# Two more places for late weight tiles, x's second tile split in halves, and the left output columns stored from ScalarE's queue

## The diff under test

Two raw places are added that lie over memory in use earlier: one over the transposed queries (with four more heads of memory beside them), free once VectorE has formed the last scaled queries (q_sc_ready 4), and one over the forget-gate buffer fgt1 with decay, free once TensorE has transposed the last keys (k_turned 8). The program that assigns tiles to places gets these two from steps V1,7 and wa,1 on. The second tile of x is loaded in two halves of 512 tokens, each split by itself, and TensorE's products with it run first for the chunks of one half and then for the other. The store of the left 384 output columns is issued by ScalarE's queue after it has computed them, not by SyncE's queue.

```diff
--- before.py
+++ after.py
@@ -175,21 +175,27 @@
 X_SLOT = RAW_SLOTS + len(LATE_RAW)
 
 
+QRY_SLOT, FGT_SLOT = X_SLOT + KC - X_APART, X_SLOT + KC - X_APART + 1
+EXTRA_RAW = {QRY_SLOT: ("V1", KC - 1), FGT_SLOT: ("wa", 1)}
+RAW_PLACES = X_SLOT + KC - X_APART + len(EXTRA_RAW)
+
+
 
 X0_CUTS = [0, 2 * P, 4 * P, T]
 X0_PARTS = len(X0_CUTS) - 1
-FIRST_SPLITS = [("w0", 0), ("x0", 0), ("x0", 1), ("x0", 2), ("w0", 1), ("x", 1), ("x", 2), ("w", 1), ("x", 3), ("x", 4), ("w", 2),
+FIRST_SPLITS = [("w0", 0), ("x0", 0), ("x0", 1), ("x0", 2), ("w0", 1), ("x1", 0), ("x1", 1), ("x", 2), ("w", 1), ("x", 3), ("x", 4), ("w", 2),
                 ("x", 5), ("x", 6), ("w", 3), ("x", 7)]
 FIRST = 4
-LOADS = [("w", 0), ("x", 0)] + [_l for _l in FIRST_SPLITS if _l[0] not in ("w0", "x0")] + [("w", _t) for _t in range(FIRST, N_TILES)]
+LOADS = [("w", 0), ("x", 0), ("x", 1)] + [_l for _l in FIRST_SPLITS if _l[0] in "wx"] + [("w", _t) for _t in range(FIRST, N_TILES)]
 STREAM = FIRST_SPLITS + [("w", _t) for _t in range(FIRST, N_TILES)]
 
 
-def place(wanted, slots, late):
+def place(wanted, slots, late, extra={}):
 
 
     free_at = {s: (-1, s) for s in range(slots)}
     free_at.update({s: (STEPS.index(("V1", 2 * tile + 1)), s) for s, tile in late.items()})
+    free_at.update({s: (STEPS.index(step), s) for s, step in extra.items()})
     before, had, placed = {}, {}, {}
     for load in wanted:
         kind, t = load
@@ -199,15 +205,20 @@
         begin, end = (0, t / KC) if kind == "x" else (FROM_STEP[t], TO_STEP[t])
         s = min(free_at, key=lambda s: free_at[s])
         assert free_at[s][0] < max(begin, 1), (load, s)
-        had[s] = had.get(s, 0) + (load not in (("x", 0), ("w", 0)))
+        had[s] = had.get(s, 0) + (load not in (("x", 0), ("x", 1), ("w", 0)))
         placed[load] = (s, before.get(s), had[s])
         before[s] = load
         free_at[s] = (end, s)
     return placed
 
 
-RAW_PLACE = place(LOADS, RAW_SLOTS, LATE_RAW)
+RAW_PLACE = place(LOADS, RAW_SLOTS, LATE_RAW, EXTRA_RAW)
 HI_PLACE = place([load for load in LOADS if load[0] == "w"], HI_SLOTS, LATE_HI)
+
+
+def x_parts(k):
+
+    return X0_PARTS + 2 * min(k, 1) + max(k - 1, 0)
 
 
 def raw_slot(t):
@@ -323,7 +334,9 @@
 
 
         (gate_b,) = overlay(("gate_b", [P, D], F32))
-        fgt = [sb(f"fgt{i}", [P, T]) for i in range(2)]
+        fgt = [sb("fgt0", [P, T])]
+        at_fgt, at_fgt_r = overlay(("at_fgt", [P, D], F32)) + overlay(("at_fgt_r", [P, D], F32R))
+        fgt.append(sb("fgt1", [P, T]))
         decay = sb("decay", [P, 1 + PAST])
 
         (ya_gated,) = overlay(("ya_gated", [P, D], F32))
@@ -331,6 +344,9 @@
         (final_g,) = overlay(("final_g", [P, D], F32))
         f_own = sb("f_own", [P, HEADS, P])
         state = sb("state", [P, HB, P])
+        at_qry, at_qry_r = overlay(("at_qry", [P, D], F32)) + overlay(("at_qry_r", [P, D], F32R))
+        raw += [at_qry, at_fgt]
+        low += [None] * (KC - X_APART) + [at_qry_r, at_fgt_r]
         qry = sb("qry", [P, HEADS, P])
         (ones_r,) = overlay(("ones_r", [P, P], F32R))
         s_gate = sb("s_gate", [P, D])
@@ -352,8 +368,9 @@
         ps_b = ctx.enter_context(nc.psum_tensor("ps_b", [P, 2 * H], F32))
 
 
-        raw_loaded = [sem(f"raw_loaded{i}") for i in range(X_SLOT + KC - X_APART)]
+        raw_loaded = [sem(f"raw_loaded{i}") for i in range(RAW_PLACES)]
         x0_loaded = [sem(f"x0_loaded{i}") for i in range(X0_PARTS)]
+        x1_loaded = [sem("x1_loaded0"), sem("x1_loaded1")]
         w0_loaded = [sem("w0_loaded0"), sem("w0_loaded1")]
         vec_loaded, ln_loaded, late_loaded, out_stored = (
             sem("vec_loaded"), sem("ln_loaded"), sem("late_loaded"), sem("out_stored"))
@@ -463,6 +480,9 @@
                 if kind == "x0":
                     sp.dma_start(part(raw[RAW_PLACE["x", 0][0]], t), part(x_t[:, 0, :], t)).then_inc(x0_loaded[t], 16)
                     continue
+                if kind == "x1":
+                    sp.dma_start(halved(raw[RAW_PLACE["x", 1][0]], t), halved(x_t[:, 1, :], t)).then_inc(x1_loaded[t], 16)
+                    continue
                 if kind == "w0":
                     sp.dma_start(halved(raw[raw_slot(0)], t), halved(w_stream[0], t)).then_inc(w0_loaded[t], 16)
                     continue
@@ -470,18 +490,22 @@
                 if before and before[0] == "x":
 
                     sp.wait_ge(sq_ready, before[1] + 1)
-                    sp.wait_ge(h_lo_ready, before[1] + X0_PARTS)
+                    sp.wait_ge(h_lo_ready, x_parts(before[1]))
                 elif before:
 
                     sp.wait_ge(tiles_done, DONE[before[1]])
                 elif slot in LATE_RAW:
 
                     sp.wait_ge(tiles_done, done("V1", LATE_RAW[slot]))
+                elif slot == QRY_SLOT:
+
+                    sp.wait_ge(q_sc_ready, 4)
+                elif slot == FGT_SLOT:
+
+                    sp.wait_ge(k_turned, HEADS)
                 sp.dma_start(raw[slot][:], x_t[:, t, :] if kind == "x" else w_stream[t]).then_inc(raw_loaded[slot], 16)
             sp.wait_ge(right_ready, 1)
             sp.dma_start(out[:, LEFT:D], gained[:, LEFT:D]).then_inc(out_stored, 16)
-            sp.wait_ge(left_ready, 1)
-            sp.dma_start(out[:, 0:LEFT], gained[:, 0:LEFT]).then_inc(out_stored, 16)
             sp.wait_ge(out_stored, 32)
 
 
@@ -559,6 +583,12 @@
                 nc.scalar.activation(part(h_hi[:, 0, :], b), part(raw[RAW_PLACE["x", 0][0]], b), ACT.Copy,
                                      scale=vecs[:, V_MIX, 0:1]).then_inc(h_hi_ready, 1)
 
+            def split_x1_half(b):
+
+                act.wait_ge(x1_loaded[b], 16)
+                nc.scalar.activation(halved(h_hi[:, 1, :], b), halved(raw[RAW_PLACE["x", 1][0]], b), ACT.Copy,
+                                     scale=vecs[:, V_MIX, 1:2]).then_inc(h_hi_ready, 1)
+
             def split_x(k):
 
                 slot, _before, count = RAW_PLACE["x", k]
@@ -585,7 +615,7 @@
                 else:
 
                     act.wait_ge(sq_ready, KC)
-                    act.wait_ge(h_lo_ready, KC - 1 + X0_PARTS)
+                    act.wait_ge(h_lo_ready, x_parts(KC - 1))
                 for c in READ_ACT[half]:
                     wait_ended(act, half, c)
                     if half == 0 and c == 0:
@@ -697,12 +727,16 @@
                 elif kind == "x0":
                     act.wait_ge(vec_loaded, 16)
                     split_x0(t)
+                elif kind == "x1":
+                    split_x1_half(t)
+                    if t:
+                        square_x(0)
                 elif kind == "x":
                     split_x(t)
                     square_x(t - 1)
                 else:
                     split_hi(t)
-                if (kind, t) == ("x", 1):
+                if (kind, t) == ("x1", 1):
                     act.wait_ge(lb_step, 2)
                     nc.scalar.activation(lb_tmp[:, 1:3, :], lb_tmp[:, 1:3, :], ACT.Exp).then_inc(lb_exp, 1)
             square_x(KC - 1)
@@ -824,6 +858,8 @@
             act.wait_ge(x2_gained, 1)
             nc.scalar.activation(gained[:, 0:LEFT], gained[:, 0:LEFT], ACT.Copy, scale=small_r[:, 1:2]
                                  ).then_inc(left_ready, 1)
+            act.wait_ge(left_ready, 1)
+            act.dma_start(out[:, 0:LEFT], gained[:, 0:LEFT]).then_inc(out_stored, 16)
 
 
         @block.vector
@@ -847,9 +883,16 @@
                                                scalar=vecs[:, V_MIX, 0:1], in1=f32(part(h_hi[:, 0, :], b)),
                                                op0=ALU.mult, op1=ALU.subtract).then_inc(h_lo_ready, 1)
 
+            def split_x1_half(b):
+
+                dve.wait_ge(h_hi_ready, X0_PARTS + b + 1)
+                nc.vector.scalar_tensor_tensor(out=halved(h_lo[:, 1, :], b), in0=halved(raw[RAW_PLACE["x", 1][0]], b),
+                                               scalar=vecs[:, V_MIX, 1:2], in1=f32(halved(h_hi[:, 1, :], b)),
+                                               op0=ALU.mult, op1=ALU.subtract).then_inc(h_lo_ready, 1)
+
             def split_x(k):
 
-                dve.wait_ge(h_hi_ready, k + X0_PARTS)
+                dve.wait_ge(h_hi_ready, x_parts(k))
                 nc.vector.scalar_tensor_tensor(out=h_lo[:, k, :], in0=raw[RAW_PLACE["x", k][0]][:],
                                                scalar=vecs[:, V_MIX, k:k + 1], in1=f32(h_hi[:, k, :]),
                                                op0=ALU.mult, op1=ALU.subtract).then_inc(h_lo_ready, 1)
@@ -898,7 +941,7 @@
                     dve.wait_ge(a_turned, 1)
                 else:
                     dve.wait_ge(sq_ready, KC)
-                    dve.wait_ge(h_lo_ready, KC - 1 + X0_PARTS)
+                    dve.wait_ge(h_lo_ready, x_parts(KC - 1))
                 for c in READ_DVE[half]:
                     wait_ended(dve, half, c)
                     nc.vector.tensor_copy(values[:, c, :], v_bank(c)).then_inc(v_read_dve, 1)
@@ -1376,10 +1421,9 @@
                 else:
```

(23 more changed lines are left out.)

## What the kernel has to compute

```python
h = rms_norm(x)                                   # x: 1024 x 1024 float32
u, v, q, f, i, g, ga, gb = split(h @ w_in)        # w_in: 1024 x 8192
a   = gelu(u) * (spatial @ layer_norm(gelu(v)) + b)
y_a = a @ w_branch_a
o   = hgrn2_chunkwise(q, f, i)                    # S_t = diag(f_t) S_(t-1) + (1 - f_t)^T i_t ; o_t = S_t^T q_t
y_b = (head_norm(o) * silu(g)) @ w_branch_b
x   = x + (sigmoid(ga) * y_a + sigmoid(gb) * y_b) @ w_out
x   = x + (silu(r @ w_gate) * (r @ w_up)) @ w_down     # r = rms_norm(x), inner width 2816
out = rms_norm(x)
```

## Where the time went without the edit

| | |
|---|---|
| time, median of 3 runs | 416.99 us (416.47 to 418.53) |
| time of the profiled execution | 418.78 us |
| span of its slowest core (core 4) | 417.1 us |
| spans of cores 0 to 7 | 414.2, 413.1, 412.9, 415.6, 417.1, 414.6, 413.8, 416.5 us |
| busy on core 4: PE, DVE, ACT | 97%, 73%, 59% of the span |
| idle on TensorE before x's second tile: cores 4, 7, 3, 0 | 1.6, 1.2, 1.2, 2.2 us |
| idle on TensorE late, 360 to 382 us: cores 4, 7, 3, 0 | 2.67, 2.12, 0.76, 0.02 us |
| DMA, core 4, 360 to 382 us | share 1.00, 332 GB/s |
| core 4, last steps: left columns computed; their store issued | 413.86; 414.15 us |

### One profiled run, no edit

One profiled execution on the slowest core, in us unless ns is written; L12 is line 12 of the kernel. 1 busy time (PEld: TensorE's weight loads), 2 busy tenths in 40 slices (PEclk: granted clock), 3 DMA queues, 4 the chain that ended last, 5 costly groups with the idle time before them and its releaser, 6 DMA issues.

```text
span 417.1 us, 5031 instructions; the slowest of 8 cores (412.9 to 417.1 us)
## 1 busy us (share of the span) xinstructions
PE 404.8 (97%) x1930; PEld 336.8 (81%) x1930; DVE 305.9 (73%) x334; ACT 244.1 (59%) x277; POOL 8.7 (2%) x24
## 2 busy tenths in 40 slices
PE   8899999999999999999999999999999999998993
PEld 7688888888888888888888888898788888876882
DVE  3697356776869937789798445275889998688794
ACT  4893233445477826686644334435879877577762
POOL 2000002100000001000000000001000000000000
PEclk9999999999999999999999999999999999999999
DMA  6992116567568538776655164697999999999931
GB/s 162 303 315 79 50 52 152 175 185 221 187 202 225 169 95 199 258 221 195 201 195 152 52 185 144 182 300 197 338 317 325 334 335 331 304 335 334 344 131 50
DMA packets 25143, 88.96 MB, mean 213 GB/s; under 512 B 2976, under 2 KB 3360, under 8 KB 25120
## 3 DMA queue, kind: packets, MB, share of 16 engines
q1 hardware_dynamic: 24048, 85.47, 64.7%
q0 software_dynamic: 928, 3.15, 3.4%
q10 hardware_dynamic: 144, 0.02, 0.0%
HBM read 88.10 MB, written 0.53 MB: 213 GB/s over the span
## 4 chain that ended last, share of the span: by engine, by line
PE 90%; DMA 6%; ACT 1%; issue 1%; SPq 1%; DVE 0%; DVEq 0%
PE proj L1529 14%; PE proj L1531 14%; PE proj L1534 14%; PE proj L1475 6%; PE proj L1477 6%; PE proj L1481 6%; DMA late_raw<-w_stream 4%; PE proj L1392 3%; PE proj L1396 3%; PE proj L1393 3%; PE ps_b L1579 3%; DMA raw<-x_t 2%; PE ps_a L1396 2%; PE ps_a L1392 2%; PE ps_b L1396 2%; PE ps_b L1392 2%
## 5 line engine op out<-in xcount | busy, mean ns | idle before, releaser
L549 ACT CAST w_hi<-raw 128x1024 fp32r<-128x1024 f32 x79 | 82.4, 1048 | 84.1 <-PE proj L1534 43.0
L835 DVE TENSOR_TENSOR w_lo<-raw,w_hi 128x1024 fp32r<-128x1024 f32 x79 | 95.7, 1220 | 40.5 <-ACT w_hi L549 40.1
L835 DVE TENSOR_TENSOR late_split<-late_raw,late_split 128x1024 fp32r<-128x1024 f32 x31 | 37.3, 1217 | 3.6 <-ACT late_split L549 3.6
L1475 PE MATMUL proj<-h_hi,w_hi 128*128 128x512 f32 x112 | 35.4, 397 | 0.0
L549 ACT CAST late_split<-late_raw 128x1024 fp32r<-128x1024 f32 x31 | 32.3, 1051 | 5.3 <-DMA late_raw<-w_stream 5.2
L1477 PE MATMUL proj<-h_lo,w_hi 128*128 128x512 f32 x112 | 34.5, 390 | 0.0
L1481 PE MATMUL proj<-h_hi,w_lo 128*128 128x512 f32 x112 | 34.5, 389 | 0.0
L1529 PE MATMUL proj<-w_hi,h_hi 128*128 128x512 f32 x96 | 30.0, 393 | 0.0
L1534 PE MATMUL proj<-w_lo,h_hi 128*128 128x512 f32 x96 | 29.6, 389 | 0.0
L1531 PE MATMUL proj<-w_hi,h_lo 128*128 128x512 f32 x96 | 29.6, 389 | 0.0
L835 DVE TENSOR_TENSOR w_lo<-raw,late_split 128x1024 fp32r<-128x1024 f32 x23 | 27.8, 1215 | 0.0
(11 more groups left out here) (310 smaller groups left out, 807.2 us busy)
## 6 DMA issues: line engine op xcount, KB each, us to landing
raw<-w_stream SPq DMA_DIRECT2D x102, 512.0 KB, 5.4
late_raw<-w_stream SPq DMA_DIRECT2D x51, 512.0 KB, 11.1
x_apart<-x_t SPq DMA_DIRECT2D x4, 512.0 KB, 13.2
raw<-x_t SPq DMA_DIRECT2D x3, 512.0 KB, 10.1
raw<-w_stream SPq DMA_DIRECT2D x2, 256.0 KB, 4.8
spatial<-w_spatial POOLq DMA_DIRECT2D x1, 512.0 KB, 6.2
hgrn_g<-rows POOLq DMA_DIRECT2D x1, 512.0 KB, 8.8
mixed<-rows POOLq DMA_DIRECT2D x1, 512.0 KB, 7.1
```

Source lines behind the costliest of these rows:

```text
L549: nc.scalar.copy(w_hi[h][:], raw[slot][:]).then_inc(w_hi_ready, 1)
L835: nc.vector.tensor_tensor(lo[:], src[:], f32(hi[:]), ALU.subtract).then_inc(w_lo_ready, 1)
L1475: nc.tensor.matmul(halved(out, b), hi, halved(h_hi[:, k, :], b), start=(k == 0), stop=False)
```

## Expected

TensorE, busy 97% of the span, was taken to bound the kernel. On core 4, 417.1 - 2.7 - 0.9 - 0.25 = 413.3; the slowest core falls 3.4 us, the median 2.6 us, giving 414.4 us, range 413.0 to 416.0.

## Measured

Run time went down by 0.58%.

The changed kernel took 415.64 us in the median of its runs against 417.53 us for the kernel before, timed beside it. The ratio is 0.9942 with a 95% interval of 0.9926 to 0.9958: 0.58% or 2.4 us faster. In some executions the cores of one die, or of both, ran at a clearly lower granted clock throughout; the medians include these executions while the ratios and means in this document leave them out, which is why the gain is 2.4 us and not 1.9. The profiled execution took 414.83 us (before 418.78); its slowest core is core 6 with a span of 413.1 us, and all eight lie between 410.8 and 413.1 us (before 412.9 to 417.1).

What follows compares the result with a forecast made beforehand.

Steps and rivals of the forecast that it cites:

- the term for the start: Start, x's second tile: the 1.59 us wait nearly all goes, part returns as a wait for w_lo, about 0.9 us stays.
- the one for the late waits: Weight tiles near 368 and 378 us: two more tiles give 3.2 us lead; waits of 2.7, 2.1, 0.8 us vanish.
- the one for the tail: End of the kernel: the left store can be issued at 413.9 and not 414.15, gaining at most 0.25 us.
- the step from there to 2.6 us for the median: Whole kernel: the profiled execution, 3.4 us faster, was slower than the median run, which must hold smaller waits; 2.6 us taken.
- The way to no gain: Start and late stretch: x's halves land no earlier, the late lead melts, 417.5 us; chance of within 0.5% was 0.30.
- the 0.4 us of the forecast: Start, w_lo: its chain still starts with the landing of x's whole second tile and moves up only 0.4 us.

## Looking back

### Why the prediction was right, and which of its steps missed

The forecast was 414.4 us, 2.6 us below the 416.99 us it started from, in a range of 413.0 to 416.0. Measured were 415.64 us, and 2.4 us less than the kernel before in runs beside it (ratio 0.9942, interval 0.9926 to 0.9958). The direction and the size held. Of the sum behind them, the term for the start was right, the one for the late waits too strong, the one for the tail wrong, and the clock was left out. Part of the close agreement is luck: the terms gave 3.4 us for the profiled execution, and the step from there to 2.6 us for the median had no measured term behind it. In the profiled executions the slowest core fell by 4.0 us (417.1 to 413.1).

**The main cause.** TensorE bounds the kernel, and the change shortens its waits in two places: for x's second tile at the start, and for weight tiles near 370 us, where the DMA engines are full. In the profiled executions TensorE's idle time fell by 1.0 us at the start (1.66 to 0.69 us in the mean over the cores) and by 1.2 us late (1.22 to 0.00), 2.2 us of the 2.5 by which the mean span fell; where the other 0.3 us come from was not found. In the three sets of runs with the whole change the mean core (the mean of all cores' spans) took 412.2 to 412.3 us; where the spans of the kernel before were taken beside it, those were 413.5 and 413.0 us. On one chip the places alone brought the mean core 0.34 us, the halves alone 0.38 us, and the whole change 0.82 us. On another the halves undone cost 0.84 us of 1.22; on a further one the places alone brought 1.28 us and the halves alone 0.47. So neither part is the cause by itself, and their shares differ from chip to chip; that the waits themselves differ by chip is the likely reason, but there are too few profiles to show it. The time counts the slowest of eight cores, mostly one where either wait was long: with the halves undone the ratio was 0.9991 and with all of the change 0.9948, on the same chip. The way to no gain that the forecast had named, halves that land no earlier and a lead that melts, did not come about: ScalarE began to round the first half 1.8 us sooner than the whole tile before (10.1 against 11.9 us in the mean over the cores). The forecast had also called the DMA engines shared by eight cores; the share in these rows is that of each core's own 16.

**Late waits: the mechanism was right, "they vanish" was too strong.** The forecast was that two more tiles would be loaded in a hole of the DMA engines behind V1 (the unit that frees the late places), and that this lead of 3.2 us exceeds waits of up to 2.7 us. Both places came free in time (loads issued at 269.2 and 271.8 us on core 6), the DMA engines' idle time between 264 and 292 us fell from 7.9 to 4.9 us in the mean over the cores, and the profiled execution has no late wait on any core. With two places fewer than before, that idle time was 10.1 us, each core waited 2.8 to 3.8 us late and the time rose by 0.89% (0.53 to 1.25), which shows that the lead sets the wait. But with the places alone one core in eight still waited 1.0 us and another 0.4; with places and halves, and weight tile 1 split early, one core waited 1.2 us and another 0.4; and in one execution with places and no halves a core waited 2.7 us late. The waits of a single profile were taken as the largest to be met; they vary by a microsecond or two from core to core and from execution to execution, and the lead must cover the unlucky one.

**Start: right, with the wait where it was forecast.** The forecast was that TensorE would start x's second tile without a wait, that the lo part of the next weight tile (w_lo) would then be late, since its chain still begins with the landing of x's whole second tile, and that 0.9 us of gain would remain. In the profiled executions the second tile's products started 1.5 us sooner in the mean over the cores (11.68 against 13.18 us) and those with w_lo 1.1 us sooner (18.04 against 19.18), behind waits for w_lo of up to 1.0 us on four of the eight cores. The chain moved up by more than the 0.4 us of the forecast: VectorE began to form w_lo 0.8 us sooner in the mean (16.73 against 17.49 us). It differs by core: on core 6, which had that longest wait, the products with w_lo started no sooner at all (18.95 us both times). Undoing the halves alone cost the mean core 0.84 us. With weight tile 1 split ahead of the square of x's second tile, the wait for w_lo was 0.2 us or less on all cores: the order of work on ScalarE and VectorE made it.

**Tail: the term of up to 0.25 us was worth nothing.** The forecast was that the store of the left columns, issued by ScalarE's queue and not by SyncE's, would start up to 0.25 us sooner and the kernel end so much sooner. It did start 0.26 us sooner behind the computation. But it took 2.6 to 2.9 us from issue to landing and not 2.3 to 2.5, and from the last step of the norm to the end the mean over the eight cores was 3.88 us before and after. The two stores overlap more and end no sooner. This is read from the two traces; no run changed the store alone. The Trainium skill, DMA: Bandwidth & Descriptors, section "Issuing engines are not separate DMA queues", says that DMAs from different engines run on the same 16 DMA engines and interleave, and that issuing from several saves only the time to initiate them. The trace agrees: the store began 0.26 us sooner, and nothing ended sooner.

**What the sum left out: the clock behind a wait.** Every wait was priced at its length. In the executions where one was long, TensorE's granted clock fell behind it to 0.50, the lower of its two levels (1.2 GHz), which cost 1.7 us more at the start of one core (with the halves undone) and 3.2 us more late on another (with two places fewer). Outside the profiled executions only the mean clock over the span is known. Of the kernel before, 16, 9 and 6% of cores on three chips had one of 0.994 or less; of the whole change, 2 of 256 cores in three sets of runs. These cores are the slow ones: on the chip with 16% they took 417.1 us and the others 414.4. That a spell behind a wait is what lowers their mean clock was seen in few profiles and is likely for the rest. How much of the 2.4 us is clock was not separated over all executions; in the profiled executions of the kernels before and after no core lost clock in either stretch, and the shorter waits alone make 2.2 us.

### What to carry to other kernels

Before a stretch in which the DMA engines are full, look for the last hole in their share and count what fits into it: buffers over memory that has just come free turn such a hole into lead, and the worst execution, not one profile, says how much is wanted. When a wait is shortened by splitting a transfer, look at the next consumer in line, whose inputs still start with the end of the whole transfer. Where the time is that of the slowest of many cores, undo each part on the same chip and compare the mean over cores as well: the places without the halves looked worthless by the slowest core (0.9991) where the whole change beside them made 0.9948.

### What the hardware showed that was not expected

Behind a wait, TensorE's clock may fall to half. The timeline of TensorE on the core with the 2.0 us wait, with x's second tile undivided (start us, us, engine, line, operation [idle before]):

```profile
13.98 0.70 PE L1458 MATMUL proj<-w_hi,h_hi 128*128 128x512 f32 x2 [2.01 <-ACT h_hi L596]
...
15.62 1.05 PE L1458 MATMUL proj<-w_hi,h_hi 128*128 128x512 f32 x2
16.47 1.05 PE L1460 MATMUL proj<-w_lo,h_hi 128*128 128x512 f32 x2
17.32 1.05 PE L1460 MATMUL ps_a<-w_lo,h_hi 128*128 128x512 f32 x2
...
19.77 0.62 PE L1463 MATMUL ps_a<-w_hi,h_lo 128*128 128x512 f32 x2
20.23 0.62 PE L1463 MATMUL ps_b<-w_hi,h_lo 128*128 128x512 f32 x2
```

The first matmuls behind the wait still run at the full clock; then a pair (x2) takes 0.85 us from start to start, and some 0.46 us again from 18.8 us on. Behind a wait of 2.6 us for a weight tile, in a kernel with two raw places fewer, the clock had begun to fall before the work came back (0.88 in the mean from 380 to 382 us, with no matmul in it). The length of the wait alone does not decide it: 2.2 us on a core of the kernel before and 2.3 us on one with the places alone, both for the same tile, left the clock at 1.00; 2.0 us here did not, nor did 1.9 us on a core with two places fewer. The Trainium skill, TensorE: Matmul & The Clock Gate, section "What's actually happening", says that the clock is either half or full, depending on how busy the array has been, and that the number of matmuls that one kernel runs at half clock when it starts varies from run to run. The traces of these kernels agree on the two levels: around these waits the granted clock is 1.00 or 0.50, and lies between (0.80, 0.88) only in stretches in which it changed.

The same program takes different times on different chips, and the kernel before more so than the changed one: the mean core of the kernel before took 414.85, 413.49 and 413.00 us on three of them, the whole change 412.27 and 412.18 us on the last two.
